# Rounded part and remainder of the tokens side by side in one matmul, in the gate and up units of two FFNs

## What was changed

In the third and fourth FFN (`l > 1`), units 2 to 10 go through a new function `wide`. It holds all four `G` banks, one for each 128 output columns (two of gate, two of up). For each weight tile one 512-column matmul multiplies `whi` with `HTh` and `HTl` side by side, and one of 256 columns adds `wlo` times `HTh` to the first half. At eviction ScalarE copies the second half of each bank out and VectorE adds the first half to it; the tanh, gate and product then work on SBUF. `HTh` and `HTl` become halves of one tile. The sums of the modulation weights, which used to be inserted in the middle of a unit, are inserted between the two steps of a down product.

```diff
-        self.HTh, self.HTl = sb("HTh", [P, 8, T], F32R), sb("HTl", [P, 8, T], F32R)
+        self.HT = sb("HT", [P, 8, 2, T], F32R)
+        self.HTh, self.HTl = self.HT[:, :, 0, :], self.HT[:, :, 1, :]
...
+    def wide(self, key, evac):
+        gs = []
+        for _ in range(4):
+            gs.append(self.gbank())
+            self.gheld[gs[-1]] = True
+        for kk in range(0, 8, 2):
+            n, lo = self.take(key)
+            used = ("pe_w", n)
+            tiles = [("pe_tile", (n, q)) for q in range(3)] + [used]
+            self.h_mm4(kk, n % NSPL, lo, gs, [self.gfree[g] for g in gs], tiles if kk == 6 else None, used)
+            self.give(n, used)
...
+                for g, free in zip(gs, evac([self.M.GB[g] for g in gs], tiles)):
+                    self.gfree[g], self.gheld[g], self.gage[g] = free, False, max(self.gage) + 1
+            self.tick()
...
         def down(v):
...
+                if l > 1 and 0 < v < 8:
+                    if kc:
+                        self.tick()
+                    else:
+                        sums()
+        def sums():
+            if self.modq:
+                self.mod_rows()
+            if self.adaq and self.steps - self.adaq[0][4] >= 4:
+                self.ada_sums(4, 0)
...
-            self.gemm(self.HT, 0, ("gu", l, v), D, "FF", ev)
+            if merged:
+                self.wide(("gu", l, v), evm)
+            else:
+                self.gemm(self.HT, 0, ("gu", l, v), D, "FF", ev)
...
+    def h_mm4(self, kb, s, lo, gs, free, tiles, used):          # TensorE
...
+        for q in range(4):
+            o = M.GB[gs[q]]
...
+            for i in range(2):
+                end = tiles is not None and i == 1
+                e.matmul(o[:, :], M.whi[:, s, i, q * P:q * P + P], M.HT[:, kb + i, :, :].rearrange("p a c -> p (a c)"),
+                         kb == 0 and i == 0, False)
+                mm = e.matmul(o[:, 0:256], M.wlo[:, s, i, q * P:q * P + P], HT.hi[:, kb + i, :], False, end)
...
+    def h_gu2(...):                                             # ScalarE
+        for q in range(4):
+            e.wait_ge(*self.at(tiles[q]))
+            e.activation(tmp.a[:, 256 * q:256 * q + 256], ps[q][:, 256:512], ACT.Copy).then_inc(*self.up(copies[q]))
+            if q == 2:
+                e.wait_ge(*self.at(adds[1]))
+                e.activation(th.a, tmp.a[:, 0:512], ACT.Tanh, scale=0.5).then_inc(*self.up(tanh))
...
+    def h_gu2(...):                                             # VectorE
+        for q in range(4):
+            s = tmp.a[:, 256 * q:256 * q + 256]
+            e.wait_ge(*self.at(copies[q]))
+            e.tensor_tensor(s, s, ps[q][:, 0:256], ALU.add).then_inc(*self.up(adds[q]))
+            if q == 2:
+                e.wait_ge(*self.at(tanh))
+                e.scalar_tensor_tensor(g, th.a, 1.0, g, ALU.add, ALU.mult).then_inc(*self.up(gated))
...
+        e.scalar_tensor_tensor(up, g, 0.5, up, ALU.mult, ALU.mult).then_inc(*self.up(u))
```

More of the change, by code:

```diff
@@ L455, in h_none @@
         pass
-    h_load = h_memset = h_piece = h_split = h_rest = h_ada = h_ada_tr = h_ada_sum = h_ada_mod = h_mm = h_mm1 = h_none
+    h_load = h_memset = h_piece = h_split = h_rest = h_ada = h_ada_tr = h_ada_sum = h_ada_mod = h_mm = h_mm1 = h_mm4 = h_none
     h_copy = h_silu = h_tanh = h_gate = h_square = h_rstd = h_mean = h_pow = h_rows = h_times = h_plus = h_none
@@ L460 @@
     h_mod_T = h_spread = h_mean2 = h_by = h_xa = h_gu0 = h_gu0_tr = h_amod = h_narrow = h_rope = h_kvT = h_none
-    h_gu = h_down = h_down1 = h_last_gain = h_last_rows = h_end = h_none
+    h_gu = h_gu2 = h_down = h_down1 = h_last_gain = h_last_rows = h_end = h_none
     h_diff = h_mem = h_dil = h_four = h_bring = h_w16 = h_sel = h_foxz = h_gla = h_mask = h_identr = h_fin = h_glaz = h_none
@@ L861, in gemm @@
         return used
+    def wide(self, key, evac):
[9 more added lines that the diff above has]
+            self.give(n, used)
+            self.step = used
+            if kk == 6:
+                for b in range(8):
+                    self.HT.free[b] = [used]
+                for g, free in zip(gs, evac([self.M.GB[g] for g in gs], tiles)):
+                    self.gfree[g], self.gheld[g], self.gage[g] = free, False, max(self.gage) + 1
+            self.tick()
     def evacuate(self, b, evac, g, full):
@@ L2021, in down @@
                 OT.free[b0 + kc] = [used]
+                if l > 1 and 0 < v < 8:
[8 more added lines that the diff above has]
+                self.ada_sums(4, 0)
+                for x in self.soon:
+                    x[0] -= 1
         for v in range(1, 11):
@@ L2026, in ffn, with evm @@
             keep = {}
+            merged = l > 1 and v > 1
+            th = self.mk_blk(2) if merged else None
+            def evm(ps, tiles):
+                adds, tanh, copies = [self.new("ve_ev") for _ in range(4)], self.new("ac_ev"), [self.new("ac_ev") for _ in range(4)]
+                keep["g"], u, hi, lo = self.new("ve_ev"), self.new("ve_ev"), self.new("ac_ev"), self.new("ve_ev" if v == 10 else "po_ev")
+                self.h_gu2(ps, tiles, tmp, th, copies, adds, tanh, keep["g"], u, (b0, OT.waits(b0, 2)), hi, lo, v == 10)
+                OT.write(b0, 2, [lo])
+                keep["r"] = [lo]
+                th.release([keep["g"]])
+                return [[x] for x in adds]
             def ev(g, ps, full):
@@ L2272, in h_mm @@
                     mm = self.three(o, a, w, start and i == 0 and q == 0, end and i == 1)
+        mm.then_inc(*self.up(used))
+    def h_mm4(self, kb, s, lo, gs, free, tiles, used):
+        e, M, HT = self.e, self.M, self.HT
+        e.wait_ge(*self.at(lo))
+        for i in range(2):
+            for x in HT.ready(kb + i):
+                e.wait_ge(*self.at(x))
+        for q in range(4):
+            o = M.GB[gs[q]]
+            if kb == 0:
+                for x in free[q]:
+                    e.wait_ge(*self.at(x))
+            for i in range(2):
+                end = tiles is not None and i == 1
+                e.matmul(o[:, :], M.whi[:, s, i, q * P:q * P + P], M.HT[:, kb + i, :, :].rearrange("p a c -> p (a c)"),
+                         kb == 0 and i == 0, False)
+                mm = e.matmul(o[:, 0:256], M.wlo[:, s, i, q * P:q * P + P], HT.hi[:, kb + i, :], False, end)
+            if tiles is not None and q < 3:
+                mm.then_inc(*self.up(tiles[q]))
         mm.then_inc(*self.up(used))
@@ L2745, in h_gu0, with h_gu2 @@
         e.activation(tmp.a[:, 0:256], ps[:, 0:256], ACT.Tanh, scale=0.5).then_inc(*self.up(tanh))
+    def h_gu2(self, ps, tiles, tmp, th, copies, adds, tanh, gated, u, dst, hi, lo, end):
+        e, OT = self.e, self.OT
+        for t in tmp.w + th.w:
+            e.wait_ge(*self.at(t))
+        for q in range(4):
[4 more added lines that the diff above has]
+                e.activation(th.a, tmp.a[:, 0:512], ACT.Tanh, scale=0.5).then_inc(*self.up(tanh))
+        b0, free = dst
+        e.wait_ge(*self.at(u))
+        for t in free:
+            e.wait_ge(*self.at(t))
+        e.activation(OT.hi[:, b0:b0 + 2, :].rearrange("p a c -> p (a c)"), tmp.a[:, 512:1024],
+                     ACT.Copy).then_inc(*self.up(hi))
     def h_gu(self, part, ps, full, tmp, tanh, gated, u, dst, hi, lo, end):
@@ L3206, in h_gu0, with h_gu2 @@
         e.scalar_tensor_tensor(act, g, 0.5, ps[:, 256:512], ALU.mult, ALU.mult).then_inc(*self.up(u))
+    def h_gu2(self, ps, tiles, tmp, th, copies, adds, tanh, gated, u, dst, hi, lo, end):
+        e, OT = self.e, self.OT
+        g, up = tmp.a[:, 0:512], tmp.a[:, 512:1024]
+        for q in range(4):
[5 more added lines that the diff above has]
+                e.scalar_tensor_tensor(g, th.a, 1.0, g, ALU.add, ALU.mult).then_inc(*self.up(gated))
+        e.wait_ge(*self.at(gated))
+        e.wait_ge(*self.at(adds[3]))
+        e.scalar_tensor_tensor(up, g, 0.5, up, ALU.mult, ALU.mult).then_inc(*self.up(u))
+        if end:
+            b0 = dst[0]
+            e.wait_ge(*self.at(hi))
+            e.tensor_tensor(OT.lo[:, b0:b0 + 2, :].rearrange("p a c -> p (a c)"), up,
+                            OT.hi[:, b0:b0 + 2, :].rearrange("p a c -> p (a c)").bitcast(F32),
+                            ALU.subtract).then_inc(*self.up(lo))
     def h_gu(self, part, ps, full, tmp, tanh, gated, u, dst, hi, lo, end):
@@ L3498, in h_rope, with h_gu2 @@
         e.tensor_tensor(dst, dst, tmp.a[:, 0:nh * 64], ALU.add).then_inc(*self.up(done))
+    def h_gu2(self, ps, tiles, tmp, th, copies, adds, tanh, gated, u, dst, hi, lo, end):
+        if end:
+            return
+        e, OT = self.e, self.OT
+        b0 = dst[0]
+        e.wait_ge(*self.at(hi))
+        e.tensor_tensor(OT.lo[:, b0:b0 + 2, :].rearrange("p a c -> p (a c)"), tmp.a[:, 512:1024],
+                        OT.hi[:, b0:b0 + 2, :].rearrange("p a c -> p (a c)").bitcast(F32),
+                        ALU.subtract).then_inc(*self.up(lo))
     def h_gu(self, part, ps, full, tmp, tanh, gated, u, dst, hi, lo, end):
```

## The program it belongs to

```python
def swiglu(h, w_gu, w_down):
    g, u = jnp.split(h @ w_gu, 2, axis=-1)
    return (jax.nn.silu(g) * u) @ w_down

def second_block(...):
    c_act = jax.nn.silu(c)
    for i in range(DEPTH_2):                       # 4 layers
        mod = c_act @ ada_w[i] + ada_b[i]          # "ada": 1024 x 6144 for each layer
        sh1, sc1, g1, sh2, sc2, g2 = jnp.split(mod, 6, axis=-1)
        ...                                        # attention mixer
        h = modulate(rmsnorm_2(x, norm_gain[i, 1]), sh2, sc2)
        x = x + g2[:, None, :] * swiglu(h, ffn_w_gu[i], ffn_w_down[i])
    return rmsnorm_2(x, final_norm)
```

## Baseline

| | value |
|---|---|
| median of three runs | 2192.23 us |
| the profiled execution's own time | 2196.12 us |
| its span | 2194.3 us |
| TensorE matmul (PE) busy | 2138.1 us, 97% |
| TensorE weight load (PEld) busy | 1904.5 us, 87% |
| VectorE (DVE) busy | 1568.4 us, 71% |
| ScalarE (ACT) busy | 1078.7 us, 49% |
| mean granted TensorE clock | 0.994 |

### One profiled run, no edit

One profiled execution on the slowest core, in us unless ns is written; L12 is line 12 of the kernel. 1 busy time (PEld: TensorE's weight loads), 2 busy tenths in 40 slices (PEclk: granted clock), 3 DMA queues, 4 the chain that ended last, 5 costly groups with the idle time before them and its releaser, 6 DMA issues. The chain is left out here.

```text
span 2194.3 us, 34064 instructions
## 1 busy us (share of the span) xinstructions
PE 2138.1 (97%) x13639; PEld 1904.5 (87%) x13639; DVE 1568.4 (71%) x2168; ACT 1078.7 (49%) x2087; POOL 189.4 (9%) x242
## 2 busy tenths in 40 slices
PE   8999999999999999999999998999999999999998
PEld 7999888879988888777999787999898899778997
DVE  6578657766776677667899677899745896657545
ACT  5454555544545564455445443454545455455433
POOL 1101001101010011010001001001000001010000
PEclk9999999999999999999999999999999999999999
DMA  9887645577786455633999444699644697535662
GB/s 300 290 267 243 223 147 158 174 234 227 251 269 205 138 168 182 216 112 120 314 346 358 160 135 144 234 360 364 227 138 144 233 358 253 165 102 177 197 205 75
DMA packets 297284, 472.47 MB, mean 215 GB/s; under 512 B 20241, under 2 KB 153051, under 8 KB 297126
## 3 DMA queue, kind: packets, MB, share of 16 engines
q1 hardware_dynamic: 286566, 440.68, 60.2%
q0 software_dynamic: 10560, 29.61, 4.6%
HBM read 465.36 MB, written 4.85 MB: 214 GB/s over the span
## 5 line engine op out<-in xcount | busy, mean ns | idle before, releaser
L150 DVE TENSOR_TENSOR wlo<-raw,whi 128x1024 fp32r<-128x1024 f32 x640 | 769.6, 1232 | 202.5 <-ACT whi L144 200.9
L144 ACT ACTIVATE whi<-raw 128x1024 fp32r<-128x1024 f32 x640 | 645.7, 1056 | 158.3 <-DMA raw<-in_ffn_w_gu 72.3
L138 PE MATMUL G<-HTh,whi 128*128 128x256 f32 x2336 | 671.7, 288 | 9.4 <-ACT pool L144 7.0
L138 PE MATMUL G<-HTh,wlo 128*128 128x256 f32 x2336 | 662.0, 283 | 0.0
L138 PE MATMUL G<-HTl,whi 128*128 128x256 f32 x2336 | 661.8, 283 | 0.0
L138 PEld LDWEIGHTS G<-HTh,whi 128*128 128x128 f32 x2336 | 448.7, 192 | 18.2 <-issue 10.6
L138 PEld LDWEIGHTS G<-HTl,whi 128*128 128x128 f32 x2336 | 448.9, 192 | 2.1
L138 PEld LDWEIGHTS G<-HTh,wlo 128*128 128x128 f32 x2336 | 448.6, 192 | 0.0
L144 ACT ACTIVATE pool<-G 128x128 f32<-128x128 f32 (+2 forms) x400 | 165.1, 433 | 533.2 <-PE G L138 473.7
L138 PE MATMUL G<-whi,HTh 128*128 128x512 f32 (+1 forms) x784 | 313.7, 400 | 9.3 <-ACT HTh L144 8.7
L138 PE MATMUL G<-whi,HTl 128*128 128x512 f32 (+1 forms) x784 | 304.1, 388 | 6.1 <-DVE HTl L158 6.1
(11 more groups left out here) (194 smaller groups left out, 2253.4 us busy)
## 6 DMA issues: line engine op xcount, KB each, us to landing
raw<-in_ada_w SPq DMA_DIRECT2D x192, 512.0 KB, 6.2
raw<-in_ffn_w_gu SPq DMA_DIRECT2D x352, 256.0 KB, 5.1
raw<-in_w_in SPq DMA_DIRECT2D x128, 512.0 KB, 4.6
raw<-in_ffn_w_down SPq DMA_DIRECT2D x88, 512.0 KB, 6.9
raw<-in_w_in SPq DMA_DIRECT2D x160, 256.0 KB, 4.6
raw<-in_swa_w_in SPq DMA_DIRECT2D x24, 512.0 KB, 4.4
pool<-mod_rows POOLq DMA_DIRECT2D x24, 512.0 KB, 6.4
raw<-in_gla_w_in SPq DMA_DIRECT2D x24, 512.0 KB, 4.9
```

The costliest lines, as they stand in the source:

```text
L138: return self.e.matmul(out, a, b, start=start, stop=stop, skip_group_check=True) if self.e else self
L144: return self.e.activation(out, a, func, bias=bias, scale=scale, accum_out=accum) if self.e else self
L150: return self.e.tensor_tensor(out, a, b, op) if self.e else self
```

## Timing with the edit

Run time stayed within half a per cent, up by 0.43%.

The median went from 2192.46 us (7 runs of the kernel before) to 2202.3 us (7 runs of the changed kernel): a ratio of 1.0043, 95% interval 1.0032 to 1.0054, or 7 to 12 us more. The profiled execution of the changed kernel took 2202.3 us, with a span of 2200.5 us.

What follows compares the result with a forecast made beforehand. The prediction took TensorE to bound the kernel where the change acts, with VectorE saturated in the third FFN. 6.8 plus 2 less 5.4 us gave about 3.4 us more: 2195.6 us, range 2186 to 2204.

Steps and rivals of the forecast that it cites:

- VectorE's additions in the third FFN: Units 2 to 5, VectorE saturated: 1.7 us more per unit delays the weights TensorE waits for by 6.8 us.
- the hold of all four banks: One unit holds every bank, so TensorE can't run on while evictions are late; with modulation sums needing a bank, 2 us allowed.
- the merged matmuls: In the 14 units not held up by VectorE, 32 merged pairs each save 0.012 us: 5.4 us less.
- a weight remainder: End of the third FFN's saturated stretch: TensorE already waits 0.41 us for it; VectorE's additions would delay it 6.8 us.
- 0.012 us per pair: One 512-column matmul at 0.228 us replaces two narrow ones at 0.24 us, in 18 units of 32 pairs.
- The strongest way to the other side: Third FFN: weights prepared ahead absorb VectorE's lag, so the kernel gets faster, 2185 us; chance of faster 0.17.
- the full 7 us: Whole TensorE gain over all 18 merged units, 576 pairs times 0.012 us, all on the path.

## Review

### Why the prediction was right in direction and too low

The prediction was 2195.6 us, 3.4 us more than before, as a sum of three terms: 6.8 us for VectorE's additions in the third FFN, 2 us for the hold of all four banks, less 5.4 us for the merged matmuls. Measured were 2202.3 us, 9.8 us over the 2192.46 of before (7 to 12), inside the range of 2186 to 2204. The prediction had given 0.51 to a time within 0.3% of before and 0.32 to a slower one; 0.43% more is the second. The cause was the right one, VectorE's additions in the FFN where VectorE has no room. The path was not: the prediction let the delay reach TensorE through a weight remainder, while in the changed kernel all 9.5 us of TensorE's waits in that stretch are for PSUM banks and none for a remainder. Two of the three terms were mis-sized, both towards too fast.

**The main cause is VectorE's time in a stretch where VectorE sets the pace.** In the third FFN it also reduces the modulation weights of the next layer, and before the change it was busy there, in a stretch of units 4 and 5, for 19.51 of 20 us while TensorE just kept up. Four additions and a wait for the tanh made an eviction longer: in units 2 to 5 one followed the other after 21.08 us instead of 19.20, which is 4 times 1.88, or 7.5 us. So late did unit 5's eviction end, counted from the down step that follows unit 1 (86.44 us instead of 78.97), and TensorE's last wait of that stretch hangs on its end: ScalarE empties the bank of the modulation sums only after it, and the matmul that needs the bank starts 3.72 us behind it. That this time is paid in full was shown from both sides. With the additions cut to 16 columns an eviction came every 19.74 us, and units 2 to 10 of that FFN took 160.16 us instead of 165.53: 5.37 us saved, where VectorE saved 4 times 1.34, or 5.36, and the bank of the sums again came 3.73 us behind the eviction. With five extra additions put alone into the evictions of the kernel before, some 1.8 us each, the same units took 8.04 us more. And with units 2 to 6 of the third FFN left as they were, the loss was gone (0.9987 of the time before, 0.9978 to 0.9997). The 6.8 us of the prediction were good: it counted 1.7 us per unit, from the duration of a small eviction, and 1.88 were measured. That it came so near is in part luck: three of the four additions start 0.33 us apart and not 0.416, but the wait of 0.37 us for the tanh had not been counted.

**The hold of the four banks and the moved sums cost about 4 us, not 2.** The third FFN took 9.90 us more. Add back the 1.72 us that the same nine units gained in the last FFN, take off VectorE's 7.5, and 4.1 us remain. With the additions cut to 16 columns the same reckoning gives 4.53 plus 1.72 less 2.2 (4 times 0.54), again 4.1 us. In that kernel TensorE's only listed waits in the stretch, 5.1 us, are for banks that a late VectorE had not yet handed back. Before the change TensorE could run on into the other two banks, with up to four weight pieces prepared ahead, and a lag of 6.95 us, by which VectorE began unit 5's eviction after TensorE had gone on to the down step (1799.46 to 1806.41), cost it only 1.4 us. After the change this lag is 3.85 us (1806.31 to 1810.16), because TensorE can't go on without a bank: 3.1 of the 4.1 us are lag that used to be hidden. The step that failed is the allowance of 2 us, which was not worked out from rows. How the 4.1 us divide between the hold itself and the new place of the modulation sums, whose transposes now wait for the first bank, was not tried.

**The gain was half of what was counted.** The prediction took a wide matmul at 0.228 us, from a row of 24 wide ones, and two narrow ones at 0.24 us, from a row of narrow ones: 0.012 us per pair. The merged kernel runs wide and narrow in turns, and there a unit took 11.29 us instead of 11.51 for its 32 pairs; with the down step beside it, a unit fell from 16.98 to 16.79 us, or 0.006 us per pair. With two wide and then two narrow ones, in a single run of the changed kernel, a unit and its down step took 16.59 us, and the 0.012 us per pair of the prediction were there. So the figure was right for matmuls beside their own width and didn't hold for a mix in turns. The Trainium skill, "TensorE: Matmul & The Clock Gate", section "Wait — 56ns, not 53.3ns?", gives back-to-back matmuls at the full clock their columns over the clock plus about 2.5 ns, which would be 0.216 and 0.109 us here as an estimate. In this case's rows both take longer (0.228 and 0.12 us in steps), and the order matters beside the number of columns, so the rows decide.

Taken together, by the two profiles: 7.5 for VectorE, plus 4.1 for the banks, less 1.72 twice for the matmuls, is 8.2 us, against 9.8 us (7 to 12) by the medians; 19 later runs of the kernel before have a median of 2194.54 us, which is 7.8 below the changed kernel.

The strongest way to the other side, that the weights prepared ahead would absorb VectorE's lag and the full 7 us come through, didn't happen, for two reasons: the pieces ahead were already used up before the change (TensorE waited 0.41 us for a remainder at the end of the stretch) and don't help against the waits for banks of the changed kernel, and the matmuls, in the order that it runs them, hadn't 7 us to give but 3.4.

### What to carry to other kernels

Before moving a sum from the accumulation in PSUM to the engine that evicts, look at that engine in each stretch where the change will run, and not at its share of the span: VectorE was busy for 71% of the whole and for 97% of the time in units 2 to 5 of the third FFN, where each microsecond added to it came out at the end. A small gain of the busiest engine is worth taking only where the others have room; leaving the saturated units out turned a loss of 0.43% into a gain of 0.13%. And using all buffers for one piece of work takes away the slack that hid another engine's lag (here 6.95 us of it before, 3.85 us after).

### What the runs showed of the hardware that had not been expected

Wide and narrow matmuls in turns cost more than the same ones in twos: 0.353 against 0.348 us a pair, over 32 pairs of a unit (the second in a single run). The reason was not looked into.

A short wait can be followed by more loss than itself. After TensorE had stood still for 2.42 us in the changed kernel, the granted clock fell to half, 1.2 GHz, for some 3 us, as its windows show:

```profile
1767.00:1768.00 1.00, 0.00 (x0) 0.00 (x0) 1.00 (x1) 0.00 (x0) 0.00 (x0) 1.00 1.06 371
1768.00:1769.00 1.00, 0.52 (x3) 0.52 (x4) 1.00 (x4) 0.21 (x1) 0.00 (x0) 0.51 1.04 377
1769.00:1770.00 1.00, 1.00 (x6) 1.00 (x5) 0.64 (x2) 0.69 (x2) 0.00 (x0) 0.50 1.06 386
1770.00:1771.00 1.00, 1.00 (x5) 0.90 (x4) 0.89 (x3) 0.00 (x0) 0.00 (x0) 0.50 1.10 414
1771.00:1772.00 1.00, 1.00 (x5) 0.76 (x5) 0.96 (x3) 0.69 (x2) 0.00 (x0) 0.79 1.00 387
```

The eight transposes after that wait took 1.97 us, those after a wait of 1.54 us 1.09 us, in its timeline of TensorE:

```profile
1768.48 1.97 PE L141 MATMUL G<-ident_t,pool 128*128 128x128 f32 x8 [2.42 <-DVE pool L150]
...
1789.54 1.09 PE L141 MATMUL G<-ident_t,pool 128*128 128x128 f32 x8 [1.54 <-DVE pool L150]
```

In the changed kernel the slower matmuls were made up by the next wait, as TensorE stood 1.54 us for VectorE before 1789.54. With the additions cut to 16 columns, a wait of 2.31 us at the same place was followed by no fall. With the extra additions in the kernel before, one of 2.36 us was: the granted clock was 0.53 and 0.50 in the two microseconds that followed, and TensorE didn't wait again in those units. In the same kernel the clock also fell (0.50 from 1796 to 1799 us) after two shorter waits close together, 1.38 us up to 1793.72 and 0.41 us up to 1794.76. So waits of about the same length did and didn't cost the clock, and the longest wait wasn't the only one that did.
